# A hybrid transformer block on one core: weight units of the delta-rule stage placed beside its preparation, its inverse rounds and its scan

## The diff under test

The eight z units move from the rounds to the preparation, two to each pass, copied out plainly with one SiLU later. Ten gate units and the first branch stay in the rounds, half a unit to a round. The other six gate units (b_late) run beside the scan, the outputs and the norm, one feature tile at a time. The head turns move from before the preparation into the first six rounds, read by ScalarE. The output norm gathers the sums of eight tiles into one compact tile, so that one square root and one reciprocal serve all. ScalarE makes the high parts of the z, second-branch and first three output units. The operands of the second branch and of the output are split by feature tile, and their first three units are multiplied tile by tile as these arrive.

```diff
-    ("b_gates", 16, UNIT, (4, 4, 4, 4)),
-    ("branch_a", 4, UNIT, (2, 2, 2, 2)), ("branch_b", 8, UNIT, (2, 2, 2, 2)),
+    ("b_gates", 10, UNIT, (3, 3, 2, 2)),
+    ("branch_a", 4, UNIT, (2, 2, 2, 2)), ("b_late", 6, UNIT, (3, 3, 0, 0)), ("branch_b", 8, UNIT, (2, 2, 2, 2)),
...
+        ROUND_UNITS = [("b_gates", n) for n in range(10)] + [("branch_a", n) for n in range(4)]
+        assert 2 * len(ROUND_UNITS) == ROUNDS
+        TURNS = 6
+        BY_ACT = ([("b_conv", n) for n in range(LOOK, 24)] + [("b_z", n) for n in range(8)]
+                  + [("branch_b", n) for n in range(8)] + [("b_out", n) for n in range(LOOK)])
+        HIGH_MADE = {unit: n + 1 for n, unit in enumerate(BY_ACT)}
...
-        def scalar_delta(act, group_norm):
+        def scalar_delta(act, cast_high, compact_root):
+            def late_gate(n):
+                act.wait_ge(units_done, FIRST["b_late"] + n + 1)
+                act.activation(gate_tile(10 + n), lin[:, n % 2, 0:SEQ], ACT.Copy).then_inc(lin_read[n % 2], 1)
+            def out_high(n):
+                act.wait_ge(S("out_scaled"), n + 1)
+                act.activation(R(OB_HI, 4, 512)[:, n], W(D_Z, 4, 512)[:, n], ACT.Copy).then_inc(S("ob_hi"), 1)
             for bt in range(4):
...
+                for n in (2 * bt, 2 * bt + 1):
+                    if n + LOOK < 8:
+                        cast_high("b_z", n + LOOK)
+                    if n == 2 * bt:
+                        act.wait_ge(S("rows_read"), bt + 1)
+                        d, dt = W(D_TMP + 1024 * (bt % 2), 4, P), W(D_TMP + 1024 * (bt % 2) + 512, 4, P)
+                        for pr in range(4):
+                            h, c = 2 * bt + pr // 2, pr % 2
+                            act.activation(d[:, pr], d[:, pr], ACT.Exp, scale=-1.0, bias=cum[:, c, h:h + 1])
+                            act.activation(dt[:, pr], dt[:, pr], ACT.Exp, bias=minus_cum[:, c, h:h + 1])
+                        act.activation(gbuf[bt % 2][:, 0:SEQ], gbuf[bt % 2][:, 0:SEQ], ACT.Exp).then_inc(S("decay_ready"), 1)
+                    act.wait_ge(units_done, FIRST["b_z"] + n + 1)
+                    act.activation(W(D_Z, 8, SEQ)[:, n], lin[:, n % 4, 0:SEQ], ACT.Copy).then_inc(lin_read[n % 4], 1)
             for t in range(ROUNDS):
                 act.wait_ge(S("q1_full"), t + 1)
...
                 dst = wide(inv_t[:, 4 * t:4 * t + 4]) if t < 4 else W(D_Q1, 2, 512)[:, t % 2]
                 act.activation(dst, q1_bank, ACT.Copy).then_inc(S("q1_read"), 1)
-                stage, n = ROUND_UNITS[t]
...
+                if t < TURNS:
+                    act.wait_ge(S("turn_full"), t + 1)
+                    for c in range(4):
+                        h, n = turned_head(t, c)
+                        dst = v_rows[:, h, n * P:(n + 1) * P] if t < 4 else k_tail[:, h]
+                        by = beta[:, n, h:h + 1] if t < 4 else tail[:, h:h + 1]
+                        ins = act.activation(dst, pair[1][:, 1, c * P:(c + 1) * P], ACT.Copy, scale=by)
+                    ins.then_inc(S("turn_read"), 1)
+                if t == TURNS:
+                    for b in range(4):
+                        act.wait_ge(lin_read[b], READS["b_z end"][b])
+                    for n in range(4):
+                        ins = act.activation(W(D_Z, 4, 512)[:, n], W(D_Z, 4, 512)[:, n], ACT.Silu)
+                    ins.then_inc(S("z_made"), 1)
+                stage, n = ROUND_UNITS[t // 2]
+                if t % 2 and stage == "b_gates":
+                    act.wait_ge(units_done, FIRST[stage] + n + 1)
+                    act.activation(gate_tile(n), lin[:, n % 4, 0:SEQ], ACT.Sigmoid).then_inc(lin_read[n % 4], 1)
+            for n in range(3):
+                late_gate(n)
+            cast_high("branch_b", 0)
+            act.activation(small[:, 16:17], ones[:, 0:1], ACT.Sqrt)
+            for n in range(4):
+                act.wait_ge(S("delta_o_full"), n + 1)
+                act.activation(out_square(n), pair[n % 2][:, n // 2], ACT.Square).then_inc(S("out_sq"), 1)
+            compact_root("out")
+            late_gate(3)
+            cast_high("branch_b", 1)
+            late_gate(4)
+            cast_high("branch_b", 2)
+            out_high(0)
+            late_gate(5)
+            for n in range(1, 4):
+                out_high(n)
+            for b in range(2):
+                act.wait_ge(lin_read[b], READS["b_late end"][b])
+            late = W(D_CV + 4096 + 2 * SEQ, 6 * SEQ)
+            act.activation(late, late, ACT.Sigmoid).then_inc(S("late_gates"), 1)
...
             four = lambda ap: ap.unsqueeze(1).broadcast_to([P, 4, P])
             for bt in range(4):
...
                 dve.tensor_tensor(d, rows, four(delta_table(1)), ALU.add)
                 dve.tensor_tensor(dt, rows, four(delta_table(2)), ALU.add)
                 dve.tensor_copy(view(gbuf[bt % 2][:, 0:SEQ], (2, P)), view(pair[0][:, 0], (2, 2, P))[:, :, 1]).then_inc(S("rows_read"), 1)
+                split_ahead("b_z", 2 * bt)
                 dve.wait_ge(S("decay_ready"), bt + 1)
                 dve.wait_ge(S("products_full"), bt + 1)
                 for pr in range(4):
...
                 dve.tensor_tensor(attn_t[:, 4 * bt:4 * bt + 4], view(pair[1][:, 0], (4, P)), dt, ALU.mult)
                 q = W(D_CV, 24, SEQ)[:, 2 * bt:2 * bt + 2, P:SEQ]
                 dve.tensor_tensor(q, q, view(gbuf[bt % 2][:, 0:SEQ], (2, P)), ALU.mult).then_inc(S("products_read"), 1)
-            dve.wait_ge(S("products_read"), 4)
-            for bt in range(4):
+                dve.wait_ge(S("products_read"), bt + 1)
                 c = slice(4 * bt, 4 * bt + 4)
                 link(dve.tensor_tensor(inv[:, c], lower[:, c], four(delta_table(3)), ALU.mult))
                 dve.tensor_tensor(inv[:, c], four(ident), inv[:, c], ALU.subtract).then_inc(S("level_ready"), 1)
+                split_ahead("b_z", 2 * bt + 1)
             for t in range(ROUNDS + 1):
...
-                if t + LOOK < ROUNDS:
...
+                if t < ROUNDS and t % 2 == 0:
+                    split_ahead(*ROUND_UNITS[t // 2])
+                if t and t % 2 == 0 and ROUND_UNITS[t // 2 - 1][0] == "branch_a":
+                    n = ROUND_UNITS[t // 2 - 1][1]
                     if n == 0:
                         for b in range(4):
                             dve.wait_ge(lin_read[b], READS["b_gates end"][b])
                     dve.wait_ge(units_done, FIRST["branch_a"] + n + 1)
                     for m in (2 * n, 2 * n + 1):
                         dve.tensor_tensor(gate_tile(m), lin[:, m % 4, 0:SEQ], gate_tile(m), ALU.mult).then_inc(lin_read[m % 4], 1)
+            dve.wait_ge(S("turn_read"), TURNS)
             for q in range(8):
                 step, hb = divmod(q, 2)
...
                 if step == 3:
                     ins = dve.tensor_copy(by_head(1), src)
                 ins.then_inc(S("scan_read"), 1)
-            o = W(D_TMP, 4, 512)
+                if q in (0, 3, 6):
+                    split_ahead("b_late", q // 3)
+            dve.wait_ge(S("z_made"), 1)
             for n in range(4):
-                dve.wait_ge(S("delta_o_full"), n + 1)
...
+                z = W(D_Z, 4, 512)[:, n]
+                dve.wait_ge(S("out_sq"), n + 1)
+                dve.tensor_tensor(z, z, pair[n % 2][:, n // 2], ALU.mult).then_inc(S("o_weighted"), 1)
+            split_ahead("b_late", 3)
+            compact_parts("out")
+            split_ahead("b_late", 4)
+            dve.wait_ge(S("o_weighted"), 4)
+            for n in range(5):
+                if n < 4:
+                    compact_scale("out", n)
+                if n == 1:
+                    split_ahead("b_late", 5)
+                if n:
+                    dve.wait_ge(S("ob_hi"), n)
+                    dve.tensor_tensor(R(OB_LO, 4, 512)[:, n - 1], W(D_Z, 4, 512)[:, n - 1], R(OB_HI, 4, 512)[:, n - 1].bitcast(F32),
+                                      ALU.subtract).then_inc(S("ob_ready"), 1)
...
+            def cast_high(stage, n):
+                u = FIRST[stage] + n
+                slot, loads, _ = PLAN[stage, n]
+                act.wait_ge(raw_loaded[slot], loads * 16)
+                act.wait_ge(units_done, u - SLOTS + 1)
+                act.activation(whi[u % SLOTS][:, :], raw[slot][:, :], ACT.Copy).then_inc(S("high_made"), 1)
...
+                if ph == "merge":
+                    for n in range(8):
+                        cast_high(*(("branch_b", n + LOOK) if n + LOOK < 8 else ("b_out", n + LOOK - 8)))
+                        act.wait_ge(S("merged"), n + 1)
+                        act.activation(R(C_MH, 8, SEQ)[:, n], gate_tile(n), ACT.Copy).then_inc(S("merged_hi"), 1)
...
-                if stage == "b_conv" and i * 4 + j >= LOOK:
-                    dve.wait_ge(S("conv_high"), i * 4 + j - LOOK + 1)
+                if isinstance(i, int) and (stage, i * bs + j) in HIGH_MADE:
+                    dve.wait_ge(S("high_made"), HIGH_MADE[stage, i * bs + j])
...
-            def eight(stage, hi, lo):
-
```

(125 more changed lines are left out.)

63 lines of the change are left out of this document (9 added, 54 removed).

## What the kernel has to compute

```python
h = rms_norm(x, norm_mix[i])
proj = h @ w_in[i]
qkv_a, qkv_b, z_b, beta_b, alpha_b, gate_a, gate_b = split_columns(proj, IN_WIDTHS)
...
qkv_b = causal_short_conv(qkv_b, conv_w[i])            # convolution and SiLU
qb, kb, vb = split_columns(qkv_b, (1024, 1024, 1024))
qb, kb = l2_norm(qb by head) * 128 ** -0.5, l2_norm(kb by head)
...
# gated_delta_rule, by chunk: decay matrix, then the inverse of a triangular matrix
a_mat = where(tril_strict, (kc * beta) @ kc^T * decay_mat, 0)
t_mat = triangular_solve(eye + a_mat, eye)
u, w = t_mat @ (vc * beta), t_mat @ (kc * beta * exp(gcum))
def step(state, xs):                                   # the scan over chunks
    v_new = ui - wi @ state
    o = qd @ state + ai @ v_new
    state = state * exp(gl) + kt^T @ v_new
...
o_b = rms_norm(o_b, dn_out_norm[i]) * silu(z_b)
merged = sigmoid(gate_a) * (o_a @ w_branch_a[i]) + sigmoid(gate_b) * (o_b @ w_branch_b[i])
x = x + merged @ w_out[i]
```

## Baseline

| | before |
|---|---|
| median of 3 runs | 2686.22 us (2684.94 to 2687.57) |
| profiled execution | 2689.26 us |
| its span | 2687.5 us |
| mean granted TensorE clock | 0.97 of full speed |
| TensorE products busy | 2526.0 us (94%) |
| VectorE busy | 1592.3 us (59%) |
| ScalarE busy | 449.8 us (17%) |
| chain that ended last | PE 88%, DVE 8%, ACT 2%, DMA 1%, issue 1% |

### Its profile

The page is one execution under the profiler, slowest core; times in us unless marked ns, Lnnn a source line. Parts: engine busy times, 40 slices in busy tenths (PEclk is TensorE's granted clock), DMA queues, the critical chain, the costliest instruction groups (busy, mean ns, idle before and its releaser), DMA issues.

```text
span 2687.5 us, 38195 instructions
## 1 busy us (share of the span) xinstructions
PE 2526.0 (94%) x15298; PEld 2146.3 (80%) x15298; DVE 1592.3 (59%) x2433; ACT 449.8 (17%) x930; POOL 5.0 (0%) x12
## 2 busy tenths in 40 slices
PE   5999999999999999999999799998997897899998
PEld 2777777877777777788887579998896896799997
DVE  3544435435544444655445548877787667889976
ACT  2000001133100000111001232112264311020001
POOL 0000000000000000000000000000000000000000
PEclk9999999999999999999999899998998899899999
DMA  5544454301354445222222204554432221335553
GB/s 212 191 173 176 172 180 171 103 23 40 138 183 165 179 179 182 79 97 98 95 95 76 87 32 161 181 184 159 157 127 71 71 95 56 126 133 183 184 188 106
DMA packets 88988, 356.79 MB, mean 133 GB/s; under 512 B 9824, under 2 KB 11104, under 8 KB 79392
## 3 DMA queue, kind: packets, MB, share of 16 engines
q1 hardware_dynamic: 86976, 349.32, 37.2%
q0 software_dynamic: 848, 4.67, 0.5%
q10 hardware_dynamic: 1040, 1.05, 0.1%
HBM read 353.95 MB, written 1.05 MB: 132 GB/s over the span
## 4 chain that ended last, share of the span: by engine, by line
PE 88%; DVE 8%; ACT 2%; DMA 1%; issue 1%; SPq 0%; DVEq 0%; ACTq 0%
PE lin L1851 24%; PE lin L1852 23%; PE lin L1853 23%; PE pair L1954 3%; PE pair L2035 2%; DMA raw_all<-w_ada 1%; PE lin L2062 1%; PE lin L1900 1%; DVE work L1433 1%; DVE wlo L1356 1%; PE lin L1901 1%; PE lin L1904 1%; PE pair L2376 1%; PE pair L2365 1%; PE lin L1859 1%; PE lin L1861 1%
## 5 line engine op out<-in xcount | busy, mean ns | idle before, releaser
L1851 PE MATMUL lin<-h_all,whi 128*128 128x256 f32 (+1 forms) x2608 | 872.1, 334 | 11.4 <-DVE wlo L1356 6.2
L1852 PE MATMUL lin<-h_all,whi 128*128 128x256 f32 (+1 forms) x2608 | 861.1, 330 | 0.0
L1853 PE MATMUL lin<-h_all,wlo 128*128 128x256 f32 (+1 forms) x2608 | 860.5, 330 | 0.0
L1356 DVE TENSOR_TENSOR wlo<-raw_all,whi 128x1024 fp32r<-128x1024 f32 (+1 forms) x529 | 636.0, 1202 | 22.8 <-ACT whi L1217 5.2
L1355 DVE CAST whi<-raw_all 128x1024 fp32r<-128x1024 f32 (+2 forms) x508 | 344.1, 677 | 401.3 <-PE lin L1853 357.5
L1851 PEld LDWEIGHTS lin<-h_all,whi 128*128 128x128 f32 x2608 | 497.7, 191 | 96.4 <-issue 45.5
L1853 PEld LDWEIGHTS lin<-h_all,wlo 128*128 128x128 f32 x2608 | 497.7, 191 | 45.0
L1852 PEld LDWEIGHTS lin<-h_all,whi 128*128 128x128 f32 x2608 | 498.0, 191 | 42.7
L1851 PE MATMUL lin<-a_all,whi 128*128 128x256 f32 (+1 forms) x1148 | 388.6, 339 | 34.8 <-DVE a_all L1403 33.3
L1852 PE MATMUL lin<-a_all,whi 128*128 128x256 f32 (+1 forms) x1148 | 384.8, 335 | 0.0
L1853 PE MATMUL lin<-a_all,wlo 128*128 128x256 f32 (+1 forms) x1148 | 384.4, 335 | 0.0
(11 more groups left out here) (303 smaller groups left out, 2007.8 us busy)
## 6 DMA issues: line engine op xcount, KB each, us to landing
raw_all<-w_up SPq DMA_DIRECT2D x176, 512.0 KB, 3.5
raw_all<-w_ada SPq DMA_DIRECT2D x72, 1024.0 KB, 4.8
raw_all<-w_down SPq DMA_DIRECT2D x64, 512.0 KB, 3.5
raw_all<-w_exp_up SPq DMA_DIRECT2D x64, 512.0 KB, 3.5
raw_all<-w_exp_down SPq DMA_DIRECT2D x32, 512.0 KB, 3.5
raw_all<-w_down SPq DMA_DIRECT2D x32, 384.0 KB, 3.0
raw_all<-w_b_qk SPq DMA_DIRECT2D x24, 512.0 KB, 3.5
raw_all<-w_b_conv SPq DMA_DIRECT2D x24, 512.0 KB, 3.5
```

What stands on the lines that cost most here:

```text
L1356: dve.tensor_tensor(wlo[s][:, 0:n], r[:, 0:n], whi[s][:, 0:n].bitcast(F32), ALU.subtract)\
L1851: pe.matmul(out_, a, hi[n], start=start and n == 0, stop=False)
L1852: pe.matmul(out_, a, lo[n], start=False, stop=False)
L1853: ins = pe.matmul(out_, b, hi[n], start=False, stop=stop and n == len(cols) - 1)
```

## Expected

TensorE was taken to bound the inverse rounds and wait in the stretches around them. Gains of 38 + 5 + 7 + 5 = 55 us, less 4 us for new waits, gave 2635 us, 8 times in 10 between 2622 and 2653.

## On the chip

Faster: a run takes 1.4% less time than it did.

| | before | after |
|---|---|---|
| median | 2686.61 us (2684.94 to 2687.57, 4 runs) | 2650.43 us (2645.46 to 2651.43, 4 runs) |
| ratio, with its 95% interval | | 0.986 [0.9847, 0.9872] |
| span of the profiled execution | 2687.5 us | 2647.7 us |
| TensorE products busy | 94% | 95% |
| ScalarE busy | 449.8 us | 485.1 us |

The change made the kernel 36 us faster. These are the lines of the chain of waits after the change that answer to the earlier trace rows: start, duration, engine, tile and line. They are, in order, the first product of the preparation, the first round, two full rounds, the last update, and the first products of the second branch, the output and the experts.

The account below looks back on a forecast made before the run.

Parts of the forecast that it names:

- the delta stage: First delta product to first branch product: rounds 38 us less, preparation 5 us less, scan, output and norm 7 us less.
- the merge: First branch product to first output product: 25 us instead of 30.0, from per-tile splits and ScalarE's high parts, 5 us less.
- The rounds: First round to last update: 14 units leave, 40.5 us less, head turns add about 3; some 107 us instead of 145.0.
- The preparation: First delta product to first round: turns go, passes wait for low-part splits and first inverse steps; 37 us instead of 41.8.
- scan, outputs and norm: Last update to first branch product: four reciprocals shrink to one, 17.3 us of late units enter; 35 us instead of 41.8.
- The allowance of 4 us: Taken off the summed gain of 55 us for new waits at the ScalarE copies and table switches.
- The other side that the forecast named: Rounds stay at 5.56 us; moved units add 40 us against 17 won elsewhere, giving 2709 us; chance of slower 0.03.

## Review

### Why the forecast came out as it did

The forecast was 2635 us, 51 us less, and the kernel took 2650.43 us, 36 us less. The direction and the size of the delta stage, from its first product to the first product of the second branch, were right: 50 us less were forecast and 49.6 measured. One term, the merge, had the wrong sign.

**The rounds** were to fall from 145.0 to 107 us by giving half of their weight units away, and took 105.9 us. A full round takes 4.11 us: 24 small products (2.67 us) and half a unit (1.45 us). TensorE stays the bound, busy for 105.5 of the 105.9 us, and ScalarE's copy fits under the half unit, as the forecast asked.

**The moved units were mostly free where they went.** Eight of the 14 weight units went beside the preparation, six beside scan, outputs and norm. The preparation was to fall from 41.8 to 37 us and took 36.6; scan, outputs and norm were to fall from 41.8 to 35 us and took 36.6. Before, TensorE was busy for 22.8 of 43 us in the preparation and 17.9 of 41 us behind the rounds (the first number behind the length is TensorE's busy time):

```profile
2061.00:2104.00 43.00, 22.81 (x122) 19.95 (x123) 23.36 (x64) 11.36 (x37) 0.00 (x0) 0.70 0.00 0
2249.00:2290.00 41.00, 17.90 (x120) 14.23 (x120) 31.64 (x32) 6.10 (x9) 0.00 (x0) 0.82 0.01 2
```

After, it was busy for 36.8 of 37 and 33.7 of 36 us:

```profile
2059.00:2096.00 37.00, 36.77 (x292) 36.77 (x293) 27.21 (x51) 17.99 (x49) 0.00 (x0) 0.92 0.28 93
2202.00:2238.00 36.00, 33.66 (x288) 32.11 (x288) 23.04 (x36) 10.31 (x18) 0.00 (x0) 1.00 0.23 74
```

With seven eighths of the moved products left out, 35.4 us of work, the time from the first delta product to the first branch product got only 6.7 us shorter. This filled idle time is the main cause of the gain: the rounds give 39.1 of the 49.6 us from the first delta product to the first branch product, and the units that left them cost little elsewhere.

What made the room is not isolated. Before, the head turns alternated with VectorE for 12.8 us, and the norm held four reciprocals of 3.35 us, where one of 1.75 us is left. The first of the four before, and the one after:

```profile
2268.20 3.35 DVE L1563 RECIPROCAL std<-std 128x512 f32<-128x512 f32 x1 [3.21 <-ACT std L1136]
...
2229.51 1.75 DVE L1691 RECIPROCAL group_rstd<-group_rstd 128x256 f32<-128x256 f32 x1
```

No run put the turns or the norm back alone.

The forecast had the preparation bound by VectorE's chain of splits. There the number was right and the wait was not, and that is luck. With the units in it TensorE waits for nothing from the first delta product to the first round: its row products come 8.42 us apart from the second pass on, which its own work of 8.45 us fills (0.89 us of rows, 1.78 of products, two units of 2.89). VectorE's passes come 9.3 to 10.0 us apart and run behind it. Without most of the moved products they still come 9.0 to 9.7 us apart, TensorE waits for them, and the first round begins 5.0 us sooner.

**The step that failed is the merge.** The forecast gave it 25 us instead of 30.0, from splits by feature tile and from ScalarE's high parts; it took 36.8 us. It counted the work that leaves VectorE and not the order in which ScalarE does it. ScalarE's queue held the copy of merged tile n ahead of the next weight unit's high part, VectorE's queue held the merge of the next tile behind that unit's low part, and each engine waited for the other: copy, high part 1.04 us, low part 1.22 us, merge, 3.88 us a tile where TensorE needs 2.89 us a unit. TensorE takes the first three output units together, so the output product could start only when the third of them was split, at the last turn of that ring; this one wait is 8.7 of the 11.1 us in which TensorE was idle in the stretch.

With nothing changed but the high part put ahead of the copy, a tile took 2.27 us, the stretch 26.0 us and the kernel 2632.17 us, ratio 0.9805 [0.9789, 0.9822]. With the output units also taken one after the other the stretch took 24.6 us, with TensorE busy throughout. So the gain that the forecast named was there, and the order of ScalarE's instructions cost 10.9 us of the stretch. Putting the whole merge back as before gave 29.7 us for the stretch and 2641.94 us; in the stretch the old merge was better than the ring by 7.1 us. The Trainium skill, page "PSUM — Partial Sum Buffer", section "Engine vs sequencer instructions", says that the queues of ScalarE and VectorE are strictly first in, first out. The trace agrees: each high part starts 0.32 us after the start of the copy ahead of it, after 2.52 us in which ScalarE did nothing, while the run with the other order shows that the unit could be worked on earlier.

**What the forecast left out** is the output product and what follows. The output's first three units, taken tile by tile together, end together, and VectorE then works through the stage at 2.53 us a unit: 32.7 us instead of 29.9. With the output units one after the other the first output product came 7.9 us sooner and the rest of the output took 4.8 us longer, as it waited 6.1 us for merged tiles that still came out of the ring: merge and output together were 3.1 us shorter. From the experts' first product to the end the profile after is 2.9 us longer than before. There the same 2640 products were busy 325.0 us at a mean granted clock of 0.97 after, and 322.1 us at 0.98 before. The run with ScalarE's order changed took 337.0 us there, 0.1 less than before, and the other runs with the change or a part of it 339.8 to 340.4 us. No run shows what sets this.

**The allowance of 4 us** for new waits at ScalarE's copies and table switches was not needed in the rounds, where TensorE waited 0.3 us in all, and too small in the merge. The other side that the forecast named, rounds that stay at 5.56 us so that the moved units come on top, was ruled out by the 4.11 us.

### What to carry to other kernels

Work taken off a bound engine can be moved into stretches where that engine waits; here 35.4 us of it cost 6.7. In the preparation the work moved in filled TensorE wholly, and 5.0 us came back there when most of it was left out. When a second engine takes over part of an operand, write down both queues side by side: an instruction that depends on nothing new, placed behind one that waits for the other engine, can close a ring whose period is the sum of both, here 3.88 us where TensorE needs 2.89. Put the work that can run ahead in front of the wait.

### What the runs showed that I had not expected

A stretch grew although the engine that it waits for was relieved: VectorE's work in the merge fell from 25.6 to 20.5 us and the stretch rose from 30.0 to 36.8 us. It was the order and not the relief: with ScalarE's order changed VectorE worked 20.0 us and the stretch took 26.0. And taking products away lowered the granted clock for those that stayed: with the moved units thinned, the mean granted clock over the same 37 us of the preparation was 0.76 of full speed instead of 0.92, both means over stretches at the two levels, 1.2 and 2.4 GHz.
